# Experts ranked one by one, expert 0 ahead of the ranking, and all gathered rows fetched back in two adding transfers

**Profile.** The page is one execution under the profiler, slowest core; times in us unless marked ns, Lnnn a source line. Parts: engine busy times, 40 slices in busy tenths (PEclk is TensorE's granted clock), DMA queues, the critical chain, the costliest instruction groups (busy, mean ns, idle before and its releaser), DMA issues.

```text
span 1072.9 us, 15141 instructions
## 1 busy us (share of the span) xinstructions
PE 1041.5 (97%) x5696; PEld 850.4 (79%) x5696; DVE 720.3 (67%) x1034; ACT 553.5 (52%) x768; POOL 105.4 (10%) x151
## 2 busy tenths in 40 slices
PE   8999999999999999999999999999999999999996
PEld 8899987888888888888887766776788877667764
DVE  5533634488687667678887735886788878357865
ACT  5444455673644444366773534675267735346750
POOL 3000020100000000003700000000128000000002
PEclk9999999999999999999999999999999999999998
DMA  9773365445476555544321878999353127789973
GB/s 295 220 228 119 118 203 172 153 161 172 143 235 195 183 189 184 187 134 143 119 78 63 331 262 325 375 348 374 68 182 119 51 70 284 272 328 371 371 286 79
DMA packets 109521, 219.71 MB, mean 205 GB/s; under 512 B 7763, under 2 KB 52459, under 8 KB 109457
## 3 DMA queue, kind: packets, MB, share of 16 engines
q1 hardware_dynamic: 105072, 209.38, 56.4%
q0 software_dynamic: 2816, 9.38, 3.4%
q10 hardware_dynamic: 1568, 0.10, 0.1%
HBM read 216.17 MB, written 4.50 MB: 206 GB/s over the span
## 4 chain that ended last, share of the span: by engine, by line
PE 79%; DVE 7%; DMA 5%; ACT 4%; POOL 3%; issue 1%; SPq 1%; DVEq 0%; POOLq 0%; ACTq 0%
PE ps L1005 18%; PE ps L1007 17%; PE ps L1006 17%; PE ps L1158 7%; PE ps L1157 3%; DMA raw<-in_w_down 3%; PE ps L1130 3%; DVE wlo L2361 2%; PE ps L1755 2%; ACT whi L1882 2%; PE ps L1096 2%; PE ps L1115 1%; PE ps L1088 1%; POOL arena L935 1%; PE ps L1421 1%
## 5 line engine op out<-in xcount | busy, mean ns | idle before, releaser
L2361 DVE TENSOR_TENSOR wlo<-raw,whi 128x2048 fp32r<-128x2048 f32 (+4 forms) x137 | 297.7, 2176 | 132.8 <-ACT whi L1882 132.1
L1882 ACT ACTIVATE whi<-raw 128x2048 fp32r<-128x2048 f32 (+4 forms) x139 | 250.5, 1805 | 164.2 <-PE ps L1007 60.9
L1005 PE MATMUL ps<-whi,act_both 128*128 128x512 f32 (+2 forms) x440 | 165.2, 375 | 1.7 <-DVE wlo L2361 1.7
L1007 PE MATMUL ps<-whi,act_both 128*128 128x512 f32 (+2 forms) x440 | 161.0, 366 | 0.0
L1006 PE MATMUL ps<-wlo,act_both 128*128 128x512 f32 (+2 forms) x440 | 160.9, 366 | 0.0
L1005 PE MATMUL ps<-whi,mix_hi 128*128 128x512 f32 x332 | 131.4, 396 | 2.8 <-DVE mix_lo L2927 1.6
L2361 DVE TENSOR_TENSOR wlo<-arena,whi 128x2048 fp32r<-128x2048 f32 (+1 forms) x42 | 89.8, 2138 | 60.7 <-ACT whi L1882 60.5
L1007 PE MATMUL ps<-whi,mix_lo 128*128 128x512 f32 x332 | 129.2, 389 | 0.0
L1006 PE MATMUL ps<-wlo,mix_hi 128*128 128x512 f32 x332 | 129.1, 389 | 0.0
L1158 PE MATMUL ps<-act_both,whi 128*128 128x512 f32 x336 | 116.4, 396 | 0.0
L1882 ACT ACTIVATE whi<-arena 128x2048 fp32r<-128x2048 f32 (+1 forms) x42 | 75.3, 1793 | 59.0 <-DMA arena<-in_w_up 28.9
(11 more groups left out here) (364 smaller groups left out, 1655.2 us busy)
## 6 DMA issues: line engine op xcount, KB each, us to landing
raw<-in_w_in SPq DMA_DIRECT2D x43, 1024.0 KB, 5.3
raw<-in_w_down SPq DMA_DIRECT2D x23, 1024.0 KB, 5.1
raw<-in_w_gu SPq DMA_DIRECT2D x22, 1024.0 KB, 5.1
arena<-in_w_gate SPq DMA_DIRECT2D x26, 512.0 KB, 5.5
arena<-in_w_up SPq DMA_DIRECT2D x26, 512.0 KB, 6.6
raw<-in_w_out SPq DMA_DIRECT2D x12, 1024.0 KB, 5.0
arena<-in_w_down SPq DMA_DIRECT2D x10, 1024.0 KB, 8.1
raw<-in_w_gate SPq DMA_DIRECT2D x18, 512.0 KB, 5.2
```

Of the source, the lines that this page charges most:

```text
L1005: pe.matmul(o, ah, bh, start=first, stop=False)
L1007: return pe.matmul(o, al, bh, start=False, stop=last)
L1882: act.activation(whi[:, c % 3, 0:n], raw_of(c, v)[:, 0:n], ACT.Copy).then_inc(hi_made, 1)
L2361: dve.tensor_tensor(wlo[:, c % 3, 0:n], raw_of(c, v)[:, 0:n], whi[:, c % 3, 0:n].bitcast(F32), ALU.subtract)\
```

**Timings so far.**

| what | us |
|---|---|
| time, median of 3 runs (1073.55 to 1074.51) | 1073.88 |
| the profiled execution's own time | 1074.84 |
| its span in the trace | 1072.9 |
| TensorE busy | 1041.5 |
| VectorE busy | 720.3 |
| ScalarE busy | 553.5 |
| GpSimd busy | 105.4 |
| the first layer's expert stage, router's end to the last expert's end, about | 586 to 757 |

**Computes.**

```python
def moe_ffn(x, w_router, router_bias, w_gate, w_up, w_down):   # 16 experts in 4 groups, hidden width 256
    scores = jax.nn.sigmoid(jnp.dot(xt, w_router))
    biased = (scores + router_bias).reshape(N, 4, 4)
    group_score = jnp.sum(lax.top_k(biased, 2)[0], axis=-1)
    g_sel = jnp.argmax(group_score, axis=-1)                   # one group per token
    ...
    _, local = lax.top_k(in_group, 2)                          # and two experts of that group
    expert_idx = g_sel[:, None] * 4 + local
    w = ...                                                    # their scores, divided by their sum
    gates = jnp.sum(jax.nn.one_hot(expert_idx, 16) * w[..., None], axis=1)
    h = jax.nn.silu(jnp.einsum('nd,edf->enf', xt, w_gate)) * jnp.einsum('nd,edf->enf', xt, w_up)
    h = h * gates.T[:, :, None]
    return jnp.einsum('enf,efd->nd', h, w_down)
# a layer: x = layer_norm(ALPHA * x + mix @ w_out); x = layer_norm(ALPHA * x + moe_ffn(x, ...))
```

**Modification.**

- All 16 experts are taken one by one. Expert 0 is fixed: it runs over all tokens, and its gate and up tiles are worked on during routing, ahead of the ranking. The other 15 are ranked by token count: ranks 0 to 2 run over all tokens, ranks 3 to 6 over gathered rows ("singles", up to 128 rows each), ranks 7 to 14 as four pairs.
- The gather now makes the rows of 12 experts: 388 columns for the singles and 368 for the pairs, where it made 320.
- Each single's and each pair's rows are copied out (eight outputs, four buffers) and written to `y_rows`. A token has rows in at most two places, so two adding fetches per token block bring them back; the turned `put` goes.
- GpSimd makes the low parts of the first three tiles.

```diff
-MOE_SEQ = [0, 1, 2, 4, 5, 6, 7, 8, 9, 10, 11, 3]
+N_GATHERED = 12
+CAPS = [min(P if r < 7 else 64, 512 // (r + 1)) for r in range(3, 3 + N_GATHERED)]
...
+MOE_SEQ = [0, 1, 2, 4, 5, 6, 7, 3]
+N_PAIRS = 4
-PAIR_IN_AFTER = {("A", 1): (0, 0), ("B", 1): (0, 1), ("A", 2): (0, 2), ("D", 0): (0, 3),
-                 ("B", 2): (1, 0), ("D", 1): (1, 1), ("B", 4): (1, 2), ("D", 2): (1, 3)}
-PAIR_OUT_AFTER = {("D", 8): (0, 0), ("B", 10): (0, 1), ("D", 9): (1, 0), ("B", 11): (1, 1)}
+PAIRS_AFTER = {("A", 1): [("P", 0, 0), ("P", 0, 1)], ("B", 1): [("P", 0, 2), ("P", 0, 3)], ("A", 2): [("P", 1, 0)],
+               ("D", 0): [("P", 1, 1)], ("B", 2): [("P", 1, 2), ("P", 1, 3)], ("A", 4): [("P", 2, 0)], ("D", 1): [("P", 2, 1)],
+               ("B", 4): [("P", 2, 2)], ("A", 5): [("P", 2, 3)], ("B", 5): [("Q", 0, 0), ("Q", 0, 1)],
+               ("A", 6): [("Q", 1, 0), ("P", 3, 0)], ("D", 4): [("Q", 1, 1), ("P", 3, 1)], ("B", 6): [("P", 3, 2), ("P", 3, 3)],
+               ("A", 7): [("Q", 2, 0)], ("D", 5): [("Q", 2, 1)], ("D", 6): [("Q", 3, 0), ("Q", 3, 1)]}
+Y_AFTER = {("B", 5): 0, ("D", 4): 2, ("D", 5): 4, ("D", 6): 6}
...
# SyncE
-                sp.wait_ge(ord_ready, l + 1)
+                def ranked(r):
+                    if r not in first:
+                        if r in (0, 8):
+                            sp.wait_ge(ord_ready, l * 2 + 1 + r // 8)
+                        first[r] = sp.value_load(vec16[0:1, r:r + 1], min_val=0, max_val=15)
+                    return first[r] + l * N_EXP
                 def row(e):
+                    return l * N_EXP if e == 0 else ranked(e - 1)
...
# GpSimd
+                for i in range(N_FIRST):
+                    n = moe_tile(l, *MOE_ORDER[i][0:2])
+                    if i == 0:
+                        pool.wait_ge(lo_made, n)
+                    pool.wait_ge(hi_made, n + 1)
+                    pool.tensor_tensor(wlo[:, n % 3, :], raw_of(n), whi[:, n % 3, :].bitcast(F32), ALU.subtract).then_inc(lo_made, 1)
+                for u in range(N_OUT):
+                    pool.wait_ge(y_hi, l * N_OUT + u + 1)
+                    for b, r in enumerate(out_ranks(u)):
+                        n, a = CAPS[r - 3], ROW_BASE[r]
+                        pool.dma_start(y_rows[a:a + n, :], y_sum[u % Y_SLOTS][64 * b:64 * b + n, :]).then_inc(y_out[u % Y_SLOTS], 16)
...
-                for t in range(TT):
-                    pool.indirect_dma_start(x_tok[:, t, :], None, y_rows, bass.IndirectOffsetOnAxis(row_at[:, t:t + 1], 0),
-                                            compute_op=ALU.add).then_inc(y_in[t], 16)
+                for j in range(2):
+                    for t in range(TT):
+                        if j:
+                            pool.wait_ge(y_out[(N_OUT - 1) % Y_SLOTS], y_landed(l, N_OUT - 1))
+                            pool.wait_ge(y_in[t], l * 32 + 16)
+                        pool.indirect_dma_start(x_tok[:, t, :], None, y_rows, bass.IndirectOffsetOnAxis(row_at[:, j, t:t + 1], 0),
+                                                compute_op=ALU.add).then_inc(y_in[t], 16)
...
# TensorE
-                keep_warm(7, 6)
...
+                def first_expert(kind, inside={}):
...
+                            pe.matmul(o, act_hi[:, k0 + k, m], wh[:, :, k, :], start=k0 + k == 0, stop=False)
+                            pe.matmul(o, act_lo[:, k0 + k, m], wh[:, :, k, :], start=False, stop=False)
...
+                    tile_ready(n)
...
+                            x = pe.matmul(o, act_hi[:, k0 + k, m], wl[:, :, k, :], start=False, stop=k0 + k == KD - 1)
...
+                def gather():
+                    pe.wait_ge(put_ready, l + 1)
+                    pe.wait_ge(xt_h, l * 2 + 2)
+                    for k in range(KD):
+                        b = GATHER_BANKS[k % 3]
+                        if k >= 3:
+                            pe.wait_ge(xg_l, l * KD + k - 2)
+                        for t in range(TT):
+                            pe.matmul(ps[:, b, 0:N_SINGLE], xk_hi[:, t, k, :], put[:, t, 0:N_SINGLE], start=t == 0, stop=False)
+                            pe.matmul(ps[:, b + 1, 0:N_PAIR], xk_hi[:, t, k, :], put[:, t, N_SINGLE:SLOTS], start=t == 0, stop=False)
...
+                first_expert("A", {("hi", 0, 1): turn_scores, ("lo", 0, 3): count})
+                first_expert("B")
+                gather()
+                for p in range(1, N_RUN - 1):
                     half_hidden("A", p)
+                    if p == 1:
+                        gather_gates()
...
-                    for i, y in enumerate((xg_hi, xg_lo)):
-                        x = pe.matmul(ps[:, DOWN_BANKS[t] + half, :].rearrange("p (k d) -> p k d", k=4), put_t[:, t * P:(t + 1) * P],
-                                      y[:, 4 * half:4 * half + 4, P:2 * P], start=False, stop=i == 1)
...
# ScalarE
+                    if u >= Y_SLOTS:
+                        act.wait_ge(y_out[u % Y_SLOTS], y_landed(l, u - Y_SLOTS))
+                    act.activation(y_sum[u % Y_SLOTS], banks(b, b + 2), ACT.Copy).then_inc(y_hi, 1)
...
# VectorE
+                lk(dve.max(sorted_key[:, 0:8], keys))
+                dve.max_index(vec16[:, 0:8], sorted_key[:, 0:8], key_sb).then_inc(ord_ready, 1)
+                lk(dve.match_replace(key_left, sorted_key[:, 0:8], key_sb, SEL))
+                lk(dve.max(sorted_key[:, 8:16], key_left))
+                dve.max_index(vec16[:, 8:16], sorted_key[:, 8:16], key_sb).then_inc(ord_ready, 1)
+                lk(dve.tensor_tensor(above, spread(key_sb, 1, N_EXP), spread(key_sb, 2, N_EXP), ALU.is_gt))
+                lk(dve.tensor_reduce(key_rank, above, AX.X, ALU.add))
...
+                for r in range(3, 3 + N_GATHERED):
+                    a, n = SINGLE_AT[r] if r < 7 else N_SINGLE + PAIR_COL[r], CAPS[r - 3]
+                    for t in range(TT):
+                        ins = dve.tensor_scalar(put[:, t, a:a + n], cst[:, C_SLOT:C_SLOT + n], place[:, t, r - 3:r - 2], None, ALU.is_equal)
+                ins.then_inc(put_ready, 1)
```

More of the change, by code:

```diff
@@ L65, with packed, single_out, out_ranks @@
 T_L = T_FFN + 3 * FFN_E
[L66 to L73, removed]
-MOE_SEQ = [0, 1, 2, 4, 5, 6, 7, 8, 9, 10, 11, 3]
+L_TILES = 39
+N_GATHERED = 12
+CAPS = [min(P if r < 7 else 64, 512 // (r + 1)) for r in range(3, 3 + N_GATHERED)]
+def packed(ranks):
+    at, n = {}, 0
+    for r in sorted(ranks, key=lambda r: CAPS[r - 3]):
+        at[r] = n
+        n += CAPS[r - 3]
+    return at, n
+SINGLE_AT, N_SINGLE = packed(range(3, 7))
+PAIR_COL, N_PAIR = packed(range(7, 15))
+SLOTS = N_SINGLE + N_PAIR
+MOE_SEQ = [0, 1, 2, 4, 5, 6, 7, 3]
 N_RUN = len(MOE_SEQ)
-GROUP_BANK = (0, 1, 0)
-Y_PLACE = (1, 3, 2)
+N_PAIRS = 4
 DOWN_BANKS = (4, 6)
 GU_BANKS = (0, 1)
+GATHER_BANKS = (4, 6, 2)
 PAIR_BANK = 3
-PAIR_IN_AFTER = {("A", 1): (0, 0), ("B", 1): (0, 1), ("A", 2): (0, 2), ("D", 0): (0, 3),
-                 ("B", 2): (1, 0), ("D", 1): (1, 1), ("B", 4): (1, 2), ("D", 2): (1, 3)}
-PAIR_OUT_AFTER = {("D", 8): (0, 0), ("B", 10): (0, 1), ("D", 9): (1, 0), ("B", 11): (1, 1)}
-PAIR_TURN_AT = (2, 4)
-PAIR_LAST = 11
+GSL_BANK, GSL_COL = 7, 400
+PAIRS_AFTER = {("A", 1): [("P", 0, 0), ("P", 0, 1)], ("B", 1): [("P", 0, 2), ("P", 0, 3)], ("A", 2): [("P", 1, 0)],
[4 rows of a table added]
+PAIR_TURN_AT = (2, 3, 4, 6)
+Y_AFTER = {("B", 5): 0, ("D", 4): 2, ("D", 5): 4, ("D", 6): 6}
+N_OUT = 8
+N_FIRST = 3
+def single_out(e):
+    return 2 * (e - 4) + 1
+def out_ranks(u):
+    return [3 + u // 2] if u % 2 else [7 + u, 8 + u]
+def row_bases():
+    at, n = {}, S
+    for u in range(N_OUT):
+        for r in out_ranks(u):
+            at[r] = n
+            n += CAPS[r - 3]
+    return at, n
+ROW_BASE, N_ROWS = row_bases()
+Y_SLOTS = 4
+def y_landed(l, u):
+    done = [len(out_ranks(x)) for x in range(N_OUT)]
+    s = u % Y_SLOTS
+    return 16 * (l * sum(done[s::Y_SLOTS]) + sum(done[s:u + 1:Y_SLOTS]))
 def wide(e):
@@ L100, in run_begins @@
 def run_begins(p):
-    return p == 0 or (wide(MOE_SEQ[p]), MOE_SEQ[p] // 4) != (wide(MOE_SEQ[p - 1]), MOE_SEQ[p - 1] // 4)
+    return p == 0 or not (wide(MOE_SEQ[p]) and wide(MOE_SEQ[p - 1]))
 def run_ends(p):
@@ L110 @@
 FLUSH = [p for p in range(N_RUN - 1) if wide(MOE_SEQ[p]) and run_ends(p)]
-GROUP_END = [p for p in range(N_RUN) if not wide(MOE_SEQ[p]) and run_ends(p)]
+N_PROD = first_product(N_RUN)
 N_HID = N_RUN + 1
-PUT_AT = 5
 def moe_order():
@@ L120, in split_tiles @@
     def split_tiles():
-        return sum(kind in "ABD" for kind, e, part in order)
+        return sum(kind in "ABD" for kind, e, i in order)
     def add(kind, e):
[L124 to L130, removed]
+        order.append((kind, e, 0))
+        for piece in PAIRS_AFTER.get((kind, e), ()):
+            order.append(piece)
+            if piece[0] == "P" and piece[2] == 3:
+                pair_in[split_tiles() - 1] = piece[1]
     for p in range(N_RUN - 1):
@@ L151, with moe_tile @@
 PAIR_ORDER = [key for key in RAW_ORDER if key[0] in "PQ"]
-MOE_AT = {key: n for n, key in enumerate(MOE_ORDER)}
```

(174 more changed lines are left out.)

435 lines of the change are left out of this document (171 added, 264 removed).

**After the run.** Run time went up by 13.1%.

The kernel after takes 1216.16 us (1210.45 to 1218.31, 4 runs), the kernel before, measured beside it, 1074.2 us: a ratio of 1.1312, 95% interval 1.1269 to 1.1356. The profiled execution took 1218.08 us, its span is 1216.3 us.

The account below looks back on a forecast made before the run. TensorE was taken to set the pace in both layers' expert stages: 12 to 13 us less, minus 2 and 1.5 at the front, leaves 8 to 9; minus some 2 of waits, twice 7 us gives 1060 us (1048 to 1073).

Parts of the forecast that it names:

- waits between pairs and loads: Expert stage, each layer: waits between pairs (one bank, eight output copies) and loads take some 2 us of the 8 to 9 us gain.
- The strongest contrary way: After the ranking: about 30 MB in some 74 us of products; at 330 GB/s 91 us or more, about 1086 us; slower 0.15.
- The front: Router scores to end of expert 0's tiles and gather, near 611 against 608.9: 2 us lost, plus 1.5 for gathering gates.
- The ranking chain on VectorE: VectorE's chain over 16 keys grows from 5.2 to 12 or 13 us, covering expert 0's tiles and perhaps 2 us more.
- the gather: Gather ahead of the second expert: 756 columns instead of 320, about 11 us where it took 4.8.
- The two fetches hide behind the last expert: End of each layer's expert stage: both fetches of written rows run during the last expert, so no time was charged for them.
- the sums of TensorE's work: Expert stage, per layer: 32.7, 1.8 and 0.8 us leave, about 23 us of pairs come in; net 12 to 13 us less.
- gathering gates: Front of each layer's expert stage: gathering the gates costs 1.5 us more.

**Why the prediction was wrong.**

It forecast 1060 us (1048 to 1073), faster; the kernel takes 1216.16 us against 1074.2, 13% slower.

- **The step that failed, and the main cause: waits between pairs and loads were put at "some 2 us" per layer, from no row; late loads cost some 50.** A split tile is one that ScalarE and VectorE first divide into its high and low part; its buffer comes free when they have done so, well ahead of TensorE. A pair piece goes to TensorE unsplit, and its buffer comes free only when TensorE has used it. With 24 pair pieces per layer instead of 12, laid up to two behind one tile, the common six buffers and the single ordered list of loads stand still again and again: three times in layer 0 SyncE issued nothing for 14 to 17 us. Split tiles waited for a buffer that a pair piece held, or behind such a load in the list: one tile went out 16.6 us after its own buffer was free (667.66 to 684.25). Then load, rounding and remainder, 12 us together, lie bare. In layer 0 the time from the second expert to the last expert's end rose from 156.7 to 206.6 us, and TensorE's idle time in it from 3.1 to 47.7. With the buffers divided between tiles and pairs and the loads issued in the order in which buffers come free, and every byte and product as they were, it took 159.6 us and the kernel 1125.98 us: 90 of the 142 us. Which of the two edits gives how much is open.
- **The idle time also costs clock.** In that part of layer 0 the granted clock averaged 0.87, against 1.00 before; right after an idle stretch of 4.45 us products started 0.43 us apart, the 1.2 GHz level, against 0.23 at 2.4 GHz. TensorE was busy there for 158.8 us, and for 143.6 us, with the same products at a clock of 0.99, when the buffers were divided and the remainders made by VectorE again: so the lower clock made its products take about 15 us longer.
- **The strongest contrary way named the right stretch but the wrong limit.** It had the transfers run out at 330 to 406 GB/s and gave 1086 us (its own figures, 91 us in place of 74 in each layer, would make up to 1094). With the loads late they ran at 241 GB/s on average from the second expert to the last one's end, 317 before, and taking 16 MB off them, with the buffers as they were, brought only 14.8 us. They are full in short stretches (407 GB/s at a DMA share of 1.03 from 780 to 800 us), and more widely only after both repairs (buffers divided, remainders back on VectorE): at 347 to 398 GB/s and a share of 0.99 to 1.04 TensorE still idles 4 us in 20. So the 10 us that TensorE saves in this part of layer 0 do not reach the time: it took 158.2 us, 156.7 before. That the transfers set this last limit is argued, not shown.
- **The front was thought to lose 2 us per layer; it lost 14 in layer 0.** The ranking chain on VectorE was sized rightly (forecast 12 to 13 us; 11.8 with VectorE undisturbed, 590.1 to 601.9, against 5.2 before), and the gather nearly (forecast 11; it took 12.5 with both repairs and 17.2 in the kernel after). The work that was moved to GpSimd (the low parts, or remainders, of the first three tiles) was not priced at all: its three subtractions of 4.6 us each held VectorE's own steps up by 4.1, 0.6 and 3.3 us, ahead of the router, in the ranking and within the gather. With them back on VectorE alone the kernel took 1200.46 us, 15.7 less; with the buffers divided as well, 1102.2 us, 23.8 less than with divided buffers alone.
- **"The two fetches hide behind the last expert" was wrong.** TensorE idles 9.99 us behind layer 0's last expert, 0.62 before. With divided buffers and the remainders on VectorE it idles 9.30 us there, and 4.06 with one fetch fewer (the kernel 1097.05 us, 5.2 less); the rest lies with the last write of rows, behind which the fetches start 11 us later than before.
- **What was right:** the sums of TensorE's work and the size of the ranking. A piece of a pair takes 1.94 us at full clock as before. From the second expert to the last one's end the products take 143.6 us with both repairs and 153.9 before, 10.4 less; the forecast has 12 to 13 less for the experts and 1.5 more for gathering gates. With both repairs the kernel still takes 1102.2 us, 28 more than before; in layer 0 about 5 us of it lie in ranking and gather, 1.5 in the experts, and 8.7 in the fetches' end.

**What to carry to other kernels.**

When work moves from a path that frees its buffer early to one that frees it at the moment of use, ask of every load in the list which event lets it go, and whether a load behind it could have gone sooner; sort the loads by that event, and give slow holders buffers of their own. An average rate of the transfers does not tell whether loads are issued early enough; a gap in the issues beside low transfers and an idle engine does. Work put on an idle engine has a price where it holds up a step that the pace waits for: three 4.6 us subtractions on GpSimd cost about 8 us per layer here.

**What the runs showed of the hardware.**

- A VectorE step with both inputs in SBUF stands still while GpSimd subtracts a 128 x 2048 tile: 3.80 us instead of 0.55, ending 0.4 us after GpSimd's end at 616.48; a step that reads PSUM and SBUF took 0.56 us inside the same GpSimd instruction. The Trainium skill, "SBUF — State Buffer", section "SBUF: two separate sides", says that a GpSimd instruction that reads SBUF and a VectorE one with two SBUF inputs take the shared ports as an exclusive lock, whichever starts first, for a whole instruction; the trace agrees, with these 3.80 and 0.56 us.
- The same subtraction takes 4.57 to 4.64 us on GpSimd and 2.29 on VectorE.
- After 4.45 us without work TensorE's products started 0.43 us apart (648.4 to 652.4, granted clock 0.50, the 1.2 GHz level), later 0.23 us apart again.
- One adding fetch of 128 rows occupied GpSimd for 1.5 to 2.8 us in layer 0 after the change, and 12.6 us passed from the start of the first fetch (818.92) to that of the last one (831.55), since the second fetch of a block waits for its first to land.
